# The first layer's two prompt tiles fetch u and v as joint 8 KB rows, weighed in 64x64 quarters

**Profile.** One profiled execution on the slowest core, in us unless ns is written; L12 is line 12 of the kernel. 1 busy time (PEld: TensorE's weight loads), 2 busy tenths in 40 slices (PEclk: granted clock), 3 DMA queues, 4 the chain that ended last, 5 costly groups with the idle time before them and its releaser, 6 DMA issues.

```text
span 2400.7 us, 22713 instructions
## 1 busy us (share of the span) xinstructions
PE 1572.1 (65%) x7578; PEld 847.7 (35%) x7578; DVE 1380.7 (58%) x3240; ACT 441.1 (18%) x1328; POOL 1257.4 (52%) x1345
## 2 busy tenths in 40 slices
PE   5978857785300265545665593589587777777777
PEld 2646745551000243213331183456132223322222
DVE  1227999635599944545314289934545556544444
ACT  1122311210000010100100021121033334333333
POOL 2111756556776676675667764755733334333332
PEclk9989978898555586667887796799789998999999
DMA  9998999999999999999999999999999999999997
GB/s 377 386 418 301 408 409 410 409 409 409 409 409 403 371 399 409 409 409 410 410 409 409 409 409 409 405 410 409 405 420 420 419 420 410 420 420 420 420 419 311
DMA packets 223435, 969.19 MB, mean 404 GB/s; under 512 B 25716, under 2 KB 26740, under 8 KB 184280
## 3 DMA queue, kind: packets, MB, share of 16 engines
q0 software_dynamic: 191104, 850.51, 87.9%
q1 hardware_dynamic: 32208, 117.22, 12.6%
q10 hardware_dynamic: 8, 0.01, 0.0%
HBM read 962.38 MB, written 5.27 MB: 403 GB/s over the span
## 4 chain that ended last, share of the span: by engine, by line
DMA 43%; DVE 23%; PE 19%; POOL 7%; issue 5%; ACT 2%; SPq 1%; POOLq 0%; DVEq 0%; ACTq 0%
DMA pair<-in_uv,eU 19%; DVE ring L878 14%; DMA ring<-in_uv,eV 13%; DMA ring<-in_uv,eU 8%; POOL ring L501 5%; PE ps L1574 5%; PE ps L1360 5%; PE ps L1343 4%; DMA wring<-in_win 2%; POOL ring L496 2%; DVE pair L878 1%; DMA wring<-in_wpq 1%; PE ps L1242 1%; PE ps L1546 1%; PE ps L1406 1%
## 5 line engine op out<-in xcount | busy, mean ns | idle before, releaser
L878 DVE CUSTOM_DVE_ANT_0 ring<-ring,ps 128x1024 f32<-128x1024 f32 x512 | 599.1, 1217 | 262.1 <-DMA ring<-in_uv,eU 162.4
L501 POOL DMA_INDIRECT ring<-in_uv,eV x512 | 490.7, 958 | 295.4 <-PE ps L1360 155.2
L496 POOL DMA_INDIRECT ring<-in_uv,eU x512 | 489.9, 957 | 246.4 <-DVE adot L878 123.8
L1343 PE MATMUL ps<-pair,dg 128*128 128x512 f32 x1024 | 498.3, 615 | 135.8 <-ACT dg L508 135.8
L1360 PE MATMUL ps<-ring,Wd 128*32 128x512 f32 x2048 | 345.1, 808 | 300.9 <-DMA ring<-in_uv,eV 296.5
L878 DVE CUSTOM_DVE_ANT_0 pair<-pair,ps 128x1024 f32<-128x1024 f32 x256 | 311.6, 1221 | 335.1 <-DMA pair<-in_uv,eU 293.0
L492 POOL DMA_INDIRECT pair<-in_uv,eU x256 | 244.0, 953 | 393.4 <-PE ps L1343 384.7
L1343 PEld LDWEIGHTS ps<-pair,dg 128*128 128x128 f32 x1024 | 179.0, 192 | 453.9 <-issue 453.9
L1360 PEld LDWEIGHTS ps<-ring,Wd 128*32 128x32 f32 x2048 | 71.7, 131 | 502.6 <-issue 498.1
L1574 PE MATMUL ps<-h,wring 128*128 128x128 f32 (+1 forms) x1024 | 193.6, 345 | 24.0 <-ACT h L622 14.1
L1574 PEld LDWEIGHTS ps<-h,wring 128*128 128x128 f32 x1024 | 163.4, 202 | 84.5 <-issue 55.5
(11 more groups left out here) (216 smaller groups left out, 1244.8 us busy)
## 6 DMA issues: line engine op xcount, KB each, us to landing
wada<-in_wada POOLq DMA_DIRECT2D x42, 1024.0 KB, 13.5
wring<-in_win SPq DMA_DIRECT2D x72, 512.0 KB, 7.2
wring<-in_wpq SPq DMA_DIRECT2D x64, 576.0 KB, 7.8
wring<-in_wout SPq DMA_DIRECT2D x32, 512.0 KB, 7.3
ring<-in_uv,eU POOLq DMA_INDIRECT x512, 15.7
ring<-in_uv,eV POOLq DMA_INDIRECT x512, 17.1
wada<-in_wada SPq DMA_DIRECT2D x6, 1024.0 KB, 13.5
wring<-in_ckT SPq DMA_DIRECT2D x8, 512.0 KB, 7.0
```

Of the source, the lines that this page charges most:

```text
L496: g.indirect_dma_start(ring[SLOT[p]][:], None, one_row, bass.IndirectOffsetOnAxis(ap=eU[t % 3][:, i:i + 1], axis=0)).then_inc(ld_r[SLOT[p] ...
L501: g.indirect_dma_start(ring[SLOT[p]][:], None, one_row, bass.IndirectOffsetOnAxis(ap=eV[t % 3][:, tok:tok + 1], axis=0)).then_inc(ld_r[SLO ...
L878: nc.vector.tensor_tensor_reduce(row, row, ps[:, 0:2, :].rearrange("p b d -> p (b d)"), 1.0, 0.0, ALU.mult, ALU.add, adot[t % 3][:, k:k + ...
L1343: ins = mm(ps[:, Y_BANK[t] + half, :], dg[f % NDG][:], pair[SLOT[p] // 2][:, D + half * 512:D + (half + 1) * 512], start=(i == 0), stop=(i ...
```

**Timings so far.**

| | before |
|---|---|
| time, median of 3 runs | 2401.96 us (2400.68 to 2402.63) |
| the profiled execution's own time | 2402.5 us |
| span of its trace | 2400.7 us |
| PE, DVE, ACT, POOL busy | 65%, 58%, 18%, 52% |
| DMA packets, bytes, mean rate | 223435, 969.19 MB, 404 GB/s |
| of these, queue of POOL's indirect gathers | 191104 packets, 850.51 MB |
| chain that ended last, by engine | DMA 43%, DVE 23%, PE 19%, POOL 7% |

**Task.**

```python
def peer_ffn(h, w_pq, sub_keys, u_tab, v_tab):
    ...
    eidx = jnp.take_along_axis(cidx, ti, axis=-1).reshape(n, PEER_HEADS * PEER_TOPK)
    gate = jax.nn.softmax(tv, axis=-1).reshape(n, PEER_HEADS * PEER_TOPK).astype(h.dtype)
    ...
    def block(args):
        hx, ei, gt = args
        a = jnp.einsum('tkd,td->tk', u_tab[ei], hx)
        w = gt * jax.nn.gelu(a, approximate=False)
        return jnp.einsum('tk,tkd->td', w, v_tab[ei])
...
def run_trunk(x, c, ...):
    ...
    for l in range(DEPTH):
        sh1, sc1, gt1, sh2, sc2, gt2 = ada_mod(c, w_ada[l], b_ada[l])
        h = rmsnorm(x, g_norm[l, 0]) * (1 + sc1) + sh1
        z = h @ w_in[l]
        ...
        x = x + gt1 * y
        h2 = rmsnorm(x, g_norm[l, 1]) * (1 + sc2) + sh2
        x = x + gt2 * peer_ffn(h2, w_pq[l], sub_keys[l], u_tab[l], v_tab[l])
```

**Patch.** Tiles 1 and 2 become "halved" (kind "h"): as in tiles 4 and 5, one gather fetches u and v of an expert together. `ORDER` has no mixed stretches any more. The tokens of tiles 1, 2 and 3 lie in SBUF (`hrow`), copied there by ACT through PSUM bank 7. Two experts at a time, ACT applies gelu and the gate and writes two 64-wide diagonals; PE weighs them in eight matmuls of 64x64 quarters, which it takes up two positions after the second expert's position. The tokens' two halves go to separate banks (0, 1 and 2, 3), the two experts of a pair to separate partition halves, and these are added when the result is turned back. Gelu now comes between the sample's ticks, so that ACT loads its table anew (`log_exp`). The second front of the sample (n == 2) is spread over other positions, and DVE takes its gather steps one or two positions further ahead in it. Bytes, gathers' targets and the final tiles stay as they are.

```diff
-TURNED = tuple(t for t in range(TILES) if t not in FUSED)
+HALVED = (1, 2)
+HROW = (1, 2, 3)
+TURNED = tuple(t for t in range(TILES) if t not in FUSED + HALVED)
 TI = {t: i for i, t in enumerate(TURNED)}
 FI = {t: i for i, t in enumerate(FUSED)}
+HI = {t: i for i, t in enumerate(HALVED)}
 NDG = 3
+KIND = tuple("f" if t in FUSED else "h" if t in HALVED else "u" for t in range(TILES))
...
-    if _l:
-        ORDER += rows("u", _t, 0, P) + rows("v", _t, 0, P) + rows("f", _t + 1, 0, P) + rows("f", _t + 2, 0, P)
-        continue
-
-    ORDER += rows("u", _t, 0, P) + rows("v", _t, 0, HEAD) + mixed(rows("v", _t, HEAD, P), rows("u", _t + 1, 0, P - HEAD))
-    ORDER += rows("u", _t + 1, P - HEAD, P) + rows("u", _t + 2, 0, LAG) + mixed(rows("u", _t + 2, LAG, P), rows("v", _t + 1, 0, P - LAG))
-    ORDER += rows("v", _t + 1, P - LAG, P)
-    ORDER += rows("v", _t + 2, 0, P)
+    ORDER += rows("u", _t, 0, P) + rows("v", _t, 0, P)
+    ORDER += rows(KIND[_t + 1], _t + 1, 0, P) + rows(KIND[_t + 2], _t + 2, 0, P)
...
+HALF_AT = {}
+RES_AT = {}
+for _p, _t in OUT_AT.items():
+    if _t in HALVED:
+        HALF_AT[_p + (4, 1)[HI[_t]]] = _t
+        RES_AT[_p + (3, 5)[HI[_t]]] = _t, 0
+        RES_AT[_p + (4, 7)[HI[_t]]] = _t, 1
+    else:
+        RES_AT[_p + (1, None, None, 3, 3, 0)[_t]] = _t, 1
+WEIGH_AT = {}
+for _p, (_kind, _n) in enumerate(ORDER):
+    if _kind == "h" and _n % 2:
+        WEIGH_AT.setdefault(_p + 2 * (_n % P < P - 1), []).append(_p)
+RES_OF = {t: p for p, (t, half) in RES_AT.items() if half}
+TWICE = HALVED + (TILES - 1,)
...
-SIZE = [2 if kind == "f" else 1 for kind, n in ORDER]
+SIZE = [2 if kind in "fh" else 1 for kind, n in ORDER]
...
-SPAN = ((0, 0), (0, FIRST_OF[T0[1]] - LEAD), (AT["u", 2 * P] + 1, FIRST_OF[3] - 17), (RES_OF[2] + 1, FIRST_OF[T0[3]] - LEAD))
+SECOND = {1: FIRST_OF[1] + 40, 3: FIRST_OF[5] - LEAD}
+SPAN = ((0, 0), (0, FIRST_OF[T0[1]] - LEAD), (SECOND[1] + 1, FIRST_OF[3] - 12), (RES_OF[2] + 1, FIRST_OF[T0[3]] - LEAD))
...
+                if gelu_set[0]:
+                    act.preload_act_table_set(LOG_EXP)
+                gelu_set[0] = False
...
+            def token_rows(t):
+
+                for half in range(2):
+                    act.wait_ge(htok_pe, tokens_before(t) + half + 1)
+                    if half == 0 and t > HROW[0]:
+                        act.wait_ge(u_dot, t * P)
+                    copy(hrow[:, half * 512:half * 512 + 512], ps[:, 7, :]).then_inc(hrow_done, 1)
+
+            def halved_diagonals(m):
+
+                t, i = m // P, m % P - 1
+                f = (HI[t] * P + i) // 2
+                act.wait_ge(u_dot, m + 1)
+                two = adot[t % 3][:, i:i + 2]
+                step(act.activation(two, two, ACT.Gelu), f_gelu)
+                gelu_set[0] = True
+                if i == 0:
+                    act.wait_ge(sel_done, t + 1)
+                for c in range(2):
+                    one = adot[t % 3][:, i + c:i + c + 1]
+                    ins = copy(one, one, scale=gate[t % 3][:, i + c:i + c + 1])
+                step(ins, f_gelu)
+                if f >= NDG:
+                    act.wait_ge(h_pe, f - NDG + 1)
+                for c in range(2):
+                    ins = copy(dg[f % NDG][:, 64 * c:64 * c + 64], cst[:, C_I2:C_I2 + 64], scale=adot[t % 3][:, i + c:i + c + 1])
+                ins.then_inc(h_diag, 1)
...
+                if t in HALVED:
+                    for r in range(2):
+                        copy(ysb[1][:, r * D:(r + 1) * D], ps[:, 2 * r:2 * r + 2, :].rearrange("p b d -> p (b d)")).then_inc(y_ev, 1)
+                    return
...
-                gathers(tick_at(n, k))
+                gathers(tick_at(n, k) + (2 if k >= T_PQ else 1) * (n == 2))
...
-                row = pair[SLOT[p] // 2][:, 0:D] if ORDER[p][0] == "f" else ring[SLOT[p]][:]
-                nc.vector.tensor_tensor_reduce(row, row, ps[:, 0:2, :].rearrange("p b d -> p (b d)"), 1.0, 0.0,
+                row = ring[SLOT[p]][:] if ORDER[p][0] == "u" else pair[SLOT[p] // 2][:, 0:D]
+                h_rows = hrow[:] if t in HROW else ps[:, 0:2, :].rearrange("p b d -> p (b d)")
+                nc.vector.tensor_tensor_reduce(row, row, h_rows, 1.0, 0.0,
...
+            def weigh_two(p):
+
+                m = ORDER[p][1]
+                t, i = m // P, m % P - 1
+                f = (HI[t] * P + i) // 2
+                if i == 0:
+                    pe.wait_ge(y_ev, turns(t))
+                    pe.wait_ge(y_add, 1)
+                row_loaded(pe, p - 1)
+                row_loaded(pe, p)
+                pe.wait_ge(h_diag, f + 1)
+                for half in range(2):
+                    for c in range(2):
+                        for r in range(2):
+                            rs_ = slice(64 * r, 64 * r + 64)
+                            ins = mm(ps[64 * c:64 * c + 64, 2 * r + half, :], dg[f % NDG][rs_, 64 * c:64 * c + 64],
+                                     pair[SLOT[p - 1 + c] // 2][rs_, D + half * 512:D + (half + 1) * 512],
+                                     start=(i == 0), stop=(i == P - 2), tile_position=(64 * r, 64 * c))
+                ins.then_inc(h_pe, 1)
+
+            def turn_halved(t, half):
+
+                if half == 0:
+                    pe.wait_ge(y_ev, turns(t + 1))
+                bank_free()
+                for k in range(4 * half, 4 * half + 4):
+                    for r in range(2):
+                        out = ps[:, 7, k % 4 * P + 64 * r:k % 4 * P + 64 * r + 64]
+                        ins = mm(out, ysb[1][:, r * D + k * P:r * D + (k + 1) * P], cst[:, C_I2:C_I2 + 64], start=True, stop=True)
+                ins.then_inc(y_pe, 1)
+                turned[3] = turns(t) + half + 1
...
-    c[:, C_IOTA:C_IOTA + P] = i[None, :]
+    c[:, C_IOTA:C_IOTA + TOPK] = i[None, :TOPK]
+    c[:, C_I2:C_I2 + 64] = i[:, None] % 64 == i[None, :64]
```

More of the change, by code:

```diff
@@ L41 @@
 LINE = (NB * SEG, HIST + SEQ)
-C_ID, C_ONE, C_BLK, C_MP, C_MS, C_IOTA, C_SEL, C_CNT = 0, 128, 256, 384, 512, 640, 768, 804
+C_ID, C_ONE, C_BLK, C_MP, C_MS, C_IOTA, C_I2, C_SEL, C_CNT = 0, 128, 256, 384, 512, 640, 656, 720, 756
 C_EPS = C_CNT + 2 * SEQ + 2
@@ L113 @@
     _t = 3 * _l
-    if _l:
-        ORDER += rows("u", _t, 0, P) + rows("v", _t, 0, P) + rows("f", _t + 1, 0, P) + rows("f", _t + 2, 0, P)
-        continue
-    ORDER += rows("u", _t, 0, P) + rows("v", _t, 0, HEAD) + mixed(rows("v", _t, HEAD, P), rows("u", _t + 1, 0, P - HEAD))
-    ORDER += rows("u", _t + 1, P - HEAD, P) + rows("u", _t + 2, 0, LAG) + mixed(rows("u", _t + 2, LAG, P), rows("v", _t + 1, 0, P - LAG))
-    ORDER += rows("v", _t + 1, P - LAG, P)
-    ORDER += rows("v", _t + 2, 0, P)
+    ORDER += rows("u", _t, 0, P) + rows("v", _t, 0, P)
+    ORDER += rows(KIND[_t + 1], _t + 1, 0, P) + rows(KIND[_t + 2], _t + 2, 0, P)
 END = len(ORDER)
 AT = {e: p for p, e in enumerate(ORDER)}
-FIRST_OF = {t: AT["f" if t in FUSED else "u", t * P] for t in range(TILES)}
+FIRST_OF = {t: AT[KIND[t], t * P] for t in range(TILES)}
 TOK_AT = {p: t for t, p in FIRST_OF.items()}
@@ L127, with turns @@
 WT_AT = {AT["v", t * P]: t for t in TURNED}
-OUT_AT = {AT["f" if t in FUSED else "v", t * P + P - 1] + 1: t for t in range(TILES)}
-RES_AT = {p + (3 if t < TILES - 1 else 0): t for p, t in OUT_AT.items()}
-RES_OF = {t: p for p, t in RES_AT.items()}
+OUT_AT = {AT["v" if t in TURNED else KIND[t], t * P + P - 1] + 1: t for t in range(TILES)}
+HALF_AT = {}
[13 more added lines that the diff above has]
+TWICE = HALVED + (TILES - 1,)
+def turns(t):
+    return sum(2 if s in TWICE else 1 for s in range(t))
 Y_BANK = (2, 2, 2, 2, 4, 2)
@@ L161, in tick_at @@
     if k >= last:
-        t = T0[n] + 1
-        return b + LEAD + (FIRST_OF[t] - LEAD - b - LEAD) * (k + 1 - last) // 8
+        return b + LEAD + (SECOND[n] - b - LEAD) * (k + 1 - last) // 8
     cost = FIRST if n == 1 else COST[:last]
@@ L221, in build @@
         eF = own("eF", [P])
+        hrow = own("hrow", [D])
         cT = own("cT", [KD, 32])
@@ L293, in build @@
         mpart = [at(f"mpart{s}", [512], G0 + 61440 + s * 2048) for s in range(2)]
-        ysb = [hg[g][:].rearrange("p k n -> p (k n)")[:, 0:D] for g in range(2)]
+        ysb = [hg[g][:].rearrange("p k n -> p (k n)") for g in range(2)]
         assert here[0] <= nc.sbuf_usable_end, (here[0], nc.sbuf_usable_end)
@@ L330, in build @@
         f_gelu, f_diag, f_pe, f_half = sem("f_gelu"), sem("f_diag"), sem("f_pe"), sem("f_half")
+        h_diag, h_pe, hrow_done = sem("h_diag"), sem("h_pe"), sem("hrow_done")
         v_pe, y_ev, y_pe, y_add = sem("v_pe"), sem("y_ev"), sem("y_pe"), sem("y_add")
@@ L357, in loaded, with tokens_before @@
             eng.wait_ge(ld_w[W_SLOT[w]], 16 * W_LOADS[w])
+        def tokens_before(t):
+            return sum(2 if s in HROW else 1 for s in range(t))
         def row_loaded(eng, p):
@@ L366, in summed, with halved @@
             eng.wait_ge(f_pe, FI[m // P] * P + m % P + 1)
+        def halved(eng, m):
+            eng.wait_ge(h_pe, (HI[m // P] * P + m % P) // 2 + 1)
```

(117 more changed lines are left out.)

**Forecast.** The prediction took DMA to bound the kernel where the change acts, and summed 2402 - 17 (joint-row rate) - 6 (hole at the second prompt tile) + 4 (new holes) = 2383 us, with a range of 2374 to 2400.

**Effect.** About level: a run takes 0.26% more time than it did.

| | before | after |
|---|---|---|
| time, median of 7 runs each | 2401.96 us (2400.34 to 2403.73) | 2409.67 us (2406.81 to 2411.66) |
| ratio to before, 95% interval | | 1.0026 [1.0017, 1.0035] |
| span of the trace | 2400.7 us | 2406.0 us |

The kernel became slower by 7.7 us, where 19 us less was forecast. (The two medians by themselves stand at 1.0032.) The profiled execution of the changed kernel was one of its shorter ones, so the two traces lie 5.3 us apart.

What follows compares the result with a forecast made beforehand.

Steps and rivals of the forecast that it cites:

- the DMA rate sets the time: Where the change acts, DMA was taken to bound the kernel, its gathers' rate holding whatever the engines do.
- joint rows lift it from 409 to 420 GB/s: 256 gathers of 8 KB rows, 268.4 MB, were to take 639 us instead of 656, 17 us less.
- the hole where DVE was saturated: At the second prompt tile, fewer dot products per byte were to return some 6 of 7.9 us lost.
- delays of ten microseconds in the release of a slot are hidden: Joint rows land 20.3 us after issue, mostly queueing, so longer release through DVE, ACT and PE was to cost nothing.
- 4 us are allowed for new holes: Allowance against the gains, for new drops in DMA rate from the longer slot release: 4 us added.
- The strongest way to a slower kernel: Sample's front and longer release empty the queue: joint rows at 390 GB/s, kernel 2428 us; chance of slower 0.10.

**Why the prediction was wrong.**

The main cause: the change also moved the tokens of tile 3, the second layer's sample, from PSUM to SBUF, because the sums of tile 2 lie in the banks that held them (with one wait of PE for these banks the tokens could go there, as the run with tile 3's tokens in PSUM shows). In this tile u rows come singly, one every 1.28 us when the whole 409 GB/s are theirs, and DVE was busy for 180 of the 200 us from 1360 to 1560 us. With both operands of the dot product in SBUF, POOL's issue of a gather took 1352 ns on the mean instead of 949, up to 2.0 us beside back-to-back dot products; in the parts of that stretch where DVE had no pause the rate fell to 246 GB/s at worst, and about 16.5 us of transfer time were lost. With tile 3's tokens alone put back into PSUM the kernel took 2393.29 us instead of 2409.67, which is 9.5 us faster than before the change. With tile 3's tokens alone moved to SBUF the unchanged kernel went from 2402.83 to 2412.39 us.

The Trainium skill's page "SBUF — State Buffer", section "Who interferes with whom", says that a DVE instruction with two SBUF inputs contends with a GpSimd instruction that reads SBUF. The traces agree: 0.94 us for an issue while the second operand is in PSUM, 2.0 us while it is in SBUF. That the read of the indices is what waits is not shown here.

Point by point:

- Forecast: the DMA rate sets the time, and joint rows lift it from 409 to 420 GB/s, 17 us less. The mechanism was right: undisturbed, the joint rows of the first layer ran at 419. For their 268.4 MB this is 15.7 us. But it was taken to hold whatever the engines do, and over the whole joint stretch, 620 to 1340 us, the holes pulled the mean rate down to 409.
- Forecast: some 6 us come back from the hole where DVE was saturated, at the choice of experts for the second prompt tile (windows at 394, 369, 333 and 379 GB/s before, 7.9 us). Too much. DVE was busy for 58% of the time in the joint rows, but the end of the expert choice is a run of instructions in which it is busy for 19.62 us of 20, and the rate fell to 320 GB/s in that window. This still costs 4.8 us, so 3.1 came back. The chain that ended last in the changed kernel shows a part of that run (start, us, engine and line). From 715.87 to 724.57 us DVE takes no dot product, and POOL waits up to 12.0 us for a slot:

```profile
718.66 2.30 DVE eq L1282
720.99 1.24 DVE eq L1283
722.25 2.30 DVE pick L1284
724.57 1.23 DVE pair L960
```

- Forecast: delays of ten microseconds in the release of a slot are hidden, and 4 us are allowed for new holes. The term was mis-sized. Two new holes came, of 4.0 and 7.0 us, and POOL's longest waits for a slot in them were 15.3 and 16.1 us. In the first (335 GB/s) PE had been busy for 20.00 us of 20 at a clock of 0.51, the level of 1.2 GHz, among others with the attention of the sample, and ACT stood 14.0 us in its program order before the softmax of that attention. In the second (272 GB/s) PE waited 15.2 us for the indices of tile 3. A release through three engines stops whenever one of the three waits in its program order for something else. Weighing the finished rows before PE's wait for the indices gave 6.1 us, measured with tile 3's tokens in PSUM. For the first hole, and for the one at 320 GB/s, the cause is read from the trace and no run moved it by itself. Two waits in the changed kernel from 905 to 945 us:

```profile
POOL pair L522 <- PE ps L1469: 23.4, 3, 15.3
...
ACT L545 <- DVE st L1139: 14.0, 1, 14.0
```

- The step that failed outright was the one left out: tile 3 keeps its separate rows, so the sum had no term for it, though the diff gave its dot products another operand. That was worth 16.4 us by the run with tile 3's tokens back in PSUM, almost the whole gain of the joint rows. Without it the kernel takes 2393.29 us, inside the forecast range of 2374 to 2400.
- The strongest way to a slower kernel was put at a mean rate of 390 GB/s over the joint rows, from an emptied queue in the sample's front. It was of the right kind for the joint stretch, whose mean was 409, but not what turned the result: without tile 3's part the kernel was faster in spite of those holes.

The balance, in transfer time: -15.7 for the rate, -7.9 for the old holes, +15.9 for the holes of the joint stretch, +16.5 for tile 3, together +8.8 us. The traces from which these terms come lie 5.3 us apart and the medians 7.7, so such a sum of windows is good to a few microseconds. By the bytes moved the changed kernel went from 7.9 us ahead at 1380 us to 8.1 us late at 1560 us, so tile 3's u rows account for 16.0 us of it; what is left of the joint stretch is a gain of 7.9 us, where 19 us had been forecast for the whole change.

**What to carry to other kernels.**

When an operand of a DVE instruction moves from PSUM to SBUF, look at what GpSimd issues in the same time, in every stage that uses the operand and not only in the stage that the change is about. A longer issue costs little where POOL waits for slots anyway; where DVE never pauses and single rows are due one after the other it comes through. Here tile 3's issues took 49.6 us longer in all (169.1 instead of 119.5), and 16.4 us of it reached the kernel's time. A buffer that several engines release in turn is held by the longest in-order wait of any of them, so put the release ahead of such a wait. A sum of terms needs one for every operand that the diff moves, also in stages whose work stays the same.

**What the hardware showed that was not expected.**

An indirect gather issued by POOL (128 indices) took 0.94 us beside DVE dot products with one operand in SBUF and one in PSUM, and 1.97 to 2.00 us beside back-to-back ones with both in SBUF. The dot product itself hardly changed (1217 and 1226 ns). In the first layer's joint rows, with DVE busy for 58% of the time, the mean issue was 1128 ns, against 949 in the second layer, whose tokens are in PSUM. There it can have cost little, since POOL was idle for 372 us waiting for PE. Right behind a hole it may cost something: the chain that ended last holds issues of 1.94 and 1.98 us from 1333.44 to 1337.66 us. No run measures this. Groups of POOL in the changed kernel, 640 to 1320 us and 1800 to 2300 us:

```profile
L522 POOL DMA_INDIRECT pair<-in_uv,eU x242 | 272.9, 1128 | 413.2 <-PE ps L1469 372.3 <-issue 40.8
```

```profile
L522 POOL DMA_INDIRECT pair<-in_uv,eU x199 | 188.8, 949 | 312.5 <-PE ps L1449 312.5
```
